# q in one piece ahead of the sums of squares, and half a power table, a scan and its entries on GpSimd

## The chip, the cores and the metric

The kernel runs on all 8 cores of one Trainium2 chip, as one launch. Each core computes 64 of the 512 tokens and streams all weights for itself; no core waits for another. The metric is the device time of the slowest core, in microseconds.

## The reference

One layer of an encoder in float32: a norm, one wide projection into u, q, k, v and two gates, a state-space mixer on u, a windowed attention on q, k, v, a gated merge, and a feed-forward part. Cut to what matters:

```python
proj = rms_norm(x, norm1_g) @ w_in            # u 1024, q 1024, k 128, v 128, gates 2 x 2048
# s5_mixer: 64 groups of 16 channels, 64 complex states each
a = exp(lam * dt)                             # one complex power base per group and state
x_ = einsum('gpc,blgc->blgp', b_bar, u)       # input of the recurrence
h = scan(h_t = a * h_{t-1} + x_t)             # over the tokens
y = einsum(c_re, h_re) - einsum(c_im, h_im) + d_skip * u
z = gelu(y); y_a = z * sigmoid(z @ w_glu + b_glu)
# attention: 16 heads, 2 kv heads, keys of the own and the previous chunk of 64, ALiBi bias, sink
y_b = softmax(q k^T / 8 + bias, sink) v
x = x + (sigmoid(gate_a) * (y_a @ w_a) + sigmoid(gate_b) * (y_b @ w_b)) @ w_o
h2 = rms_norm(x, norm2_g)
x = x + (silu(h2 @ w_gate) * (h2 @ w_up)) @ w_down
out = rms_norm(x, normf_g)
```

## The kernel before

**Streams and units.** The weights other than u's come as 210 units of 1 MB ([128, 2048] floats), in the order of the list UNITS: q0 (8 units), kv (2), g0 to g3 (the gates, 8 each), b0 and b1 (w_b, 4 each), l0 (w_glu, 4), a0 and a1 (w_a), o0 and o1 (w_o), F0 to F10 (gate and up), then w_down. They lie in a ring of places in SBUF, 16 at first and a few more later (GROWS). SP issues one DMA for each unit (line 390), in order. Where the place was in use, SP first waits until units_done says that TensorE is through with the unit that lay there, some 14 units before. From unit 54 on (CLOSE) SP also waits until the third unit before has landed (FLIGHT), so three are outstanding; before that as many as places allow. TensorE takes a stream's part "g1:2-3" as one pair of units: eight matmuls, 16 in the records (line 1001, which is inside stream()), and then counts two units done.

**Before the streams.** u is computed for 512 tokens with split operands, 16 steps of k of 24 matmuls (line 979) into eight PSUM banks. In the last step the eight tiles are finished one by one; after the fourth tile (i == 3) stands the first pair of q0, then the sums of squares of x (lines 1045 to 1049), on which the norm's root and every scaled eviction wait, and then the last four tiles.

**The list ORDER.** It is one list of steps, and each engine walks it and does its own part of each step. The names: "u_turn" transposes the own tokens' u. "tab0" to "tab7" transpose the power table of a (on TensorE, line 1131), 4 groups of states each; "past0" to "past7" (TensorE line 1145, VectorE lines 771 to 776) sum the earlier 448 tokens into 4 states per group with these tables. "power1" is the second half's power table, made on VectorE by doubling (double(), lines 345 to 348: four instructions for each doubling, in blocks of groups): the first half's is made during u. "b_turn" transposes b_bar, "bu0" to "bu7" (TensorE line 1120) multiply it with the own u; GpSimd masks u for it into u_bd (line 458), which has two buffers. "spread0/1" copies powers into a_dup on GpSimd (lines 435 and 438). "scan0", "scan1" run the recurrence over 8 steps of 8 blocks at once for each half of the groups (complex_add, lines 156 to 159), "join" combines the past, "entry" steps over the blocks, "fix" adds the entries, and "y0", "y1" (line 1191) multiply by c. After y1 come the gelu and zz, which l0 needs. "scores", "exps", "probs", "values", "yb" are the attention. "turn X" evicts stream X and transposes it. Tables, u_bd, scans and entries all meet through semaphores: power_ready, bd_ready, own_in, dup_ready, past_ready, entry_ready, fixed.

An instruction on VectorE that reads what the one before it wrote waits for a semaphore of its own (class Chain, mine). Both engines' chains are strictly in order.

## Time and profile before

| | us |
|---|---|
| median of 3 runs (723.8 to 724.71) | 724.04 |
| the profiled execution as a whole | 730.18 |
| its span on the slowest core, core 6 | 728.4 |
| fastest core in it, core 4 | 720.7 |
| TensorE matmuls busy on core 6 | 602.2 |
| VectorE busy | 200.9 |
| ScalarE busy | 107.5 |
| GpSimd busy | 22.7 |

The page is of core 6; a view of another core says so. A row of a timeline gives the start in us from the span's start, the duration, the engine, the line, the operation, what it writes and reads, and how many records are merged in it. TensorE's own clock is granted by a throttle; 1.00 is 2.4 GHz, and a share between 0.5 and 1 in a window is a mixture of the two levels. A DMA issue's time to landing is counted from SP's issue to the last of its bytes.

### The profile page before, as it was taken

Reading aid. Unit: us, or ns where it says so; the run is one execution under the profiler, and the core shown is the slowest. Engines: PE = TensorE matmul, PEld = TensorE weight load, DVE = VectorE, ACT = ScalarE, POOL = GpSimd, SP = SyncE. Lnnn points to the kernel's source line nnn. Section 1 sums busy time; section 2 is a strip of 40 time slices with the busy share of each in tenths; the row PEclk is TensorE's granted clock in tenths of the full one; section 3 lists DMA queues with packets and bytes.
Section 4 is the critical chain, followed back from the end, with each engine's and each line's share of the span. In section 5 each row is a group of like instructions: output and inputs, shape, how many; then the busy total and the mean of one; then the engine's idle time right before and its main releaser. Section 6 shows DMA issues by size and latency. Waiting matters only on the chain.

```text
span 728.4 us, 7766 instructions; the slowest of 8 cores (720.7 to 728.4 us)
## 1 busy us (share of the span) xinstructions
PE 602.2 (83%) x3173; PEld 281.9 (39%) x3173; DVE 200.9 (28%) x421; ACT 107.5 (15%) x196; POOL 22.7 (3%) x35
## 2 busy tenths in 40 slices
PE   9999999999979288998987787777787777878664
PEld 7888847534434123332242222222222222224332
DVE  4987411599999711000000000000000000000001
ACT  5544441242121000011010000000000000001000
POOL 0000003032010000000000000000000000000000
PEclk9999999999989789887787778979777888788999
DMA  8999999999997999999999999999999999999995
GB/s 226 283 262 338 342 345 319 337 338 343 341 328 260 321 315 322 339 343 338 345 338 337 339 343 342 338 340 338 343 344 328 336 344 340 348 341 327 338 336 170
DMA packets 44754, 236.65 MB, mean 325 GB/s; under 512 B 6416, under 2 KB 15760, under 8 KB 17840
## 3 DMA queue, kind: packets, MB, share of 16 engines
q1 hardware_dynamic: 43648, 233.85, 96.1%
q10 hardware_dynamic: 864, 1.72, 0.7%
q0 software_dynamic: 208, 0.59, 0.4%
q8 instruction: 25, 0.41, 0.2%
q14 instruction: 9, 0.07, 0.0%
HBM read 235.56 MB, written 0.52 MB: 324 GB/s over the span
## 4 chain that ended last, share of the span: by engine, by line
DMA 54%; PE 30%; DVE 13%; issue 1%; ACT 1%; SPq 0%; DVEq 0%
DMA ring<-w_d 19%; DMA ring<-w_U 17%; DMA ring<-w_G 17%; PE acc L1001 14%; PE side L979 6%; DVE tmp L156 3%; PE turn L979 3%; PE acc L979 3%; DVE own L157 2%; DVE own L159 2%; PE side L1145 1%; DVE power L345 1%; DVE b_tmp L346 1%; DMA w_raw<-w_u 1%; PE side L1131 1%
## 5 line engine op out<-in xcount | busy, mean ns | idle before, releaser
L1001 PE MATMUL acc<-ring,xg 128*64 128x512 f32 x1024 | 272.7, 683 | 53.5 <-DMA ring<-w_U 52.2
L1001 PEld LDWEIGHTS acc<-ring,xg 128*64 128x64 f32 x1024 | 84.9, 153 | 219.8 <-issue 218.6
L944 DVE SCALAR_TENSOR_TENSOR s_c<-s_b,turn 128x256 f32<-128x256 f32 x11 | 4.6, 421 | 237.8 <-ACT s_b L637 237.8
L1001 PE MATMUL acc<-ring,m_t 128*64 128x512 f32 x176 | 49.8, 720 | 15.4 <-DMA ring<-w_d 13.9
L1005 PE MATMUL acc<-ring,m_t 128*64 128x256 f32 x352 | 44.5, 399 | 20.0 <-DMA ring<-w_d 19.8
L1005 PEld LDWEIGHTS acc<-ring,m_t 128*64 128x64 f32 x352 | 25.1, 141 | 38.7 <-DMA ring<-w_d 26.3
L1001 PEld LDWEIGHTS acc<-ring,m_t 128*64 128x64 f32 x176 | 15.5, 159 | 48.9 <-issue 47.2
L1001 PE MATMUL acc<-ring,mrg 128*64 128x512 f32 x128 | 33.0, 681 | 1.5 <-DVE mrg L934 1.5
L906 DVE SCALAR_TENSOR_TENSOR g_sb<-acc,resid 128x256 f32<-128x256 f32 (+1 forms) x3 | 1.5, 514 | 116.8 <-PE acc L1001 63.9
L546 ACT ACTIVATE g_sb<-acc,col 128x512 f32<-128x512 f32 x11 | 7.6, 686 | 159.8 <-PE acc L1001 158.1
L696 DVE TENSOR_TENSOR w_low<-w_raw,wk_hi 128x1024 fp32r<-128x1024 f32 x16 | 19.6, 1225 | 17.9 <-ACT wk_hi L496 15.7
L1225 PEld LDWEIGHTS turn<-ident,g_sb 128*128 128x128 f32 x100 | 11.1, 146 | 25.6 <-issue 17.9
L1225 PE MATMUL turn<-ident,g_sb 128*128 128x128 f32 x100 | 17.7, 302 | 3.4 <-ACT g_sb L546 2.9
L979 PE MATMUL side<-w_low,xk_hi 128*128 128x512 f32 x64 | 20.2, 391 | 0.1
L979 PE MATMUL side<-wk_hi,xk_hi 128*128 128x512 f32 x64 | 20.1, 391 | 0.0
L979 PE MATMUL side<-wk_hi,x_low 128*128 128x512 f32 x64 | 20.0, 389 | 0.0
L1001 PEld LDWEIGHTS acc<-ring,mrg 128*64 128x64 f32 x128 | 10.1, 153 | 22.7 <-issue 21.0
L1001 PE MATMUL acc<-ring,ya 128*64 128x512 f32 x64 | 15.9, 654 | 2.2 <-DVE ya L926 2.2
L496 ACT ACTIVATE wk_hi<-w_raw 128x1024 fp32r<-128x1024 f32 x15 | 15.7, 1049 | 5.8 <-DMA w_raw<-w_u 5.8
L488 ACT ACTIVATE xk_hi<-x_raw,vecs 128x512 fp32r<-128x512 f32 x16 | 11.6, 722 | 33.1 <-PE side L979 33.0
L1001 PE MATMUL acc<-ring,yb 128*64 128x512 f32 x64 | 14.4, 597 | 0.7 <-ACT yb L600 0.7
L156 DVE TENSOR_TENSOR tmp<-tmp,a_dup 128x512 f32<-128x512 f32 (+1 forms) x30 | 14.2, 473 | 0.9
(224 smaller groups left out, 545.8 us busy)
## 6 DMA issues: line engine op xcount, KB each, us to landing
ring<-w_G SPq DMA_DIRECT2D x44, 1024.0 KB, 9.2
ring<-w_U SPq DMA_DIRECT2D x44, 1024.0 KB, 9.1
ring<-w_d SPq DMA_DIRECT2D x43, 1024.0 KB, 9.2
ring<-w_g SPq DMA_DIRECT2D x32, 1024.0 KB, 18.8
ring<-w_o SPq DMA_DIRECT2D x16, 1024.0 KB, 9.6
ring<-w_q SPq DMA_DIRECT2D x8, 1024.0 KB, 20.2
ring<-w_b SPq DMA_DIRECT2D x8, 1024.0 KB, 23.4
ring<-w_a SPq DMA_DIRECT2D x8, 1024.0 KB, 9.3
```

What stands on the lines that cost most here:

```text
L156: mine(v.tensor_tensor(t, prev.unsqueeze(2).to_broadcast(shape), a.unsqueeze(1).to_broadcast(shape), ALU.mult))
L157: mine(v.tensor_tensor(into, cur, t[:, :, 0], ALU.add))
L159: return v.tensor_tensor(by_part, by_part, t[:, :, 1].rearrange("p n (r g) -> p n r g", r=2)[:, :, ::-1, :], ALU.add)
L345: mine.count(v.tensor_tensor(power[:, gs, :, new], power[:, gs, :, old], a_re, ALU.mult))
L488: run(xk_hi[k % 2][:, :], x_of(x_raw, k), ACT.Copy, scale=vecs[:, k:k + 1]).then_inc(xhi_ready, 1)
L496: run(w_hi, w_of(w_raw, k), ACT.Copy).then_inc(whi_ready, 1)
L546: run(g_sb[nb % 2][:, :], acc[nb % 2][:, :], ACT.Copy, scale=scale).then_inc(g_ready, 1)
L696: v.tensor_tensor(w_of(w_low, k), w_of(w_raw, k), wk_hi[k % 2][:, :].bitcast(F32).rearrange("p (c n) -> p c n", n=P), ALU.subtract).then_i ...
L979: return mm(u_bank[i][:, :], x, w, start=start, stop=stop)
L1001: ins = mm(acc[nb % 2][rows, :], still[job[0]][:, k, :], k_tiles(ring[PLACE[us[e]]], NB)[:, j, :], **flags)
L1005: ins = mm(acc[nb % 2][rows, 0:NB // 2], still[job[0]][:, k, :], w, **flags)
L1225: ins = flip(turned_into[:, i], g_sb[nb % 2][:, P * i:P * i + P], ident[:, :])
```

## The change

Three things are changed.

First, all four pairs of q0 are streamed inside u's last k, after the fourth tile, instead of the first pair alone. "kv" now stands ahead of "u_turn".

Second, GpSimd takes over work of VectorE. In its step "tab1" it makes the power table of the first 8 of the second half's 16 groups (half of them, 44 instructions in blocks of at most 256 elements), while VectorE makes the other 8 in "power1". Tab4 and tab5 wait for GpSimd's part (power_low), tab6 and tab7 for VectorE's. GpSimd also does scan1 (in halves of four blocks), join1 and entry1, and fix1 on VectorE waits for entry1_ready. The negation of half of c_pad moves from GpSimd to ScalarE, and the first two u_bd are made in the step "kv". The entries of the two halves have buffers of their own, so join1 no longer waits for fix0.

Third, ORDER is new between the streams: the second half's tables and past steps come two streams earlier, bu0 and bu1 ahead of g1, scores and probs about two pairs earlier.

```diff
-ORDER = ["q0:0-1", "q0:1-4", "u_turn", "kv", "tab0", "g0:0-1", "turn q0", "past0", "tab1", "g0:1-2", "past1", "tab2", "g0:2-3", "past2", "tab3",
-         "g0:3-4", "past3", "b_turn", "power1", "g1:0-1", "turn g0", "bu0", "bu1", "g1:1-2", "bu2", "bu3",
...
+ORDER = ["q0:0-4", "kv", "u_turn", "tab0", "g0:0-1", "turn q0", "past0", "tab1", "g0:1-2", "past1", "tab2", "g0:2-3", "past2", "tab3",
+         "g0:3-4", "past3", "b_turn", "power1", "bu0", "bu1", "g1:0-1", "turn g0", "bu2", "bu3", "g1:1-2", "tab4", "scan0 1-4", "bu4", "bu5",
...
+                elif step == "tab1":
+
+                    pool.wait_ge(tab_done, 4)
+                    pool.wait_ge(dup_ready, 8)
+                    m = HP // 2
+                    mine(v.tensor_copy(power[:, 0:m, :, POS - 2], lam[:, 8:10, HP:HP + m].rearrange("p r g -> p g r")))
+                    for n in (1, 2, 4, 8, 16, 32, 64):
+                        wide = min(m, P // n)
+                        for g0 in range(0, m, wide):
+                            double(v, mine, p_pool, n, g0, g0 + wide)
+                    v.memset(col[:, 2:3], 0.0).then_inc(power_low, 1)
...
-                    elif ct >= 2:
+                    if ct >= 2:
                         pool.wait_ge(bu_done, ct - 1)
+                        own_rows(ct)
...
+                elif step == "scan1":
+
+                    pool.wait_ge(own_in, 8)
+                    pool.wait_ge(dup_ready, 16)
+                    by_four = p_pool[:, :].rearrange("p (n q w) -> p n q w", q=2, w=2 * HP)
+                    for s in range(1, L):
+                        for m in (0, MO // 2):
+                            ms = slice(m, m + MO // 2)
+                            mine(complex_add(v, mine, own[1][:, s, ms], own[1][:, s - 1, ms], a_dup[:, 1, 0], MO // 2, by_four))
+                elif step == "join1":
+
+                    pool.wait_ge(past_ready, 8)
+                    join(v, mine, 1, p_pool)
+                elif step == "entry1":
+
+                    enter(v, mine, 1, p_pool, entry1_ready)
...
+                elif step == "skip":
+                    act.wait_ge(c_here, 16)
+                    run(c_pad[:, 1], c_pad[:, 1], ACT.Copy, scale=-1.0).then_inc(c_ready, 1)
...
-                    for n in (1, 2, 4, 8, 16, 32):
-                        double(v, mine, b_tmp, n, 0, HP)
-                    for g0 in (0, HP // 2):
-                        double(v, mine, b_tmp, 64, g0, g0 + HP // 2)
+                        double(v, mine, tmp, n, HP // 2, HP)
+                    for g0 in (HP // 2, HP * 3 // 4):
+                        double(v, mine, tmp, 64, g0, g0 + HP // 4)
...
-                            stream("q0", 0, 1)
+                            stream("q0", 0, KT // UK)
...
-                    pe.wait_ge(power_ready, 1 + ct // 4)
+                    pe.wait_ge(*((power_ready, 1) if ct < 4 else (power_low, 1) if ct < 6 else (power_ready, 2)))
```

Where the instructions stand now. In the rows below, lines of the kernel after are 40 higher than those of before, so L1041 is the same line as L1001 in before; side, acc and turn are PSUM banks, and ring_NN is one place of the ring (ring_49 and ring_50 hold q0's first pair, ring_55 and ring_56 its last).

TensorE at u's last k, before: the end of the first pair of q0, the squares, the first matmul of the fifth tile.

```order
L1001 MATMUL acc<-ring_49,xg 64x512
L1001 MATMUL acc<-ring_50,xg 64x512
L1045 MATMUL side<-sq_all,ones 128x64
L1046 MATMUL side<-ones,sq_all 64x1
L1047 MATMUL side<-ones,sq_all 64x1
L1045 MATMUL side<-sq_all,ones 128x64
L1046 MATMUL side<-ones,sq_all 64x1
L1047 MATMUL side<-ones,sq_all 64x1
L1049 MATMUL side<-ones,sq_all 128x1 x4
```

And after, at the same place.

```order
L1041 MATMUL acc<-ring_55,xg 64x512
L1041 MATMUL acc<-ring_56,xg 64x512
L1085 MATMUL side<-sq_all,ones 128x64
L1086 MATMUL side<-ones,sq_all 64x1
L1087 MATMUL side<-ones,sq_all 64x1
L1085 MATMUL side<-sq_all,ones 128x64
L1086 MATMUL side<-ones,sq_all 64x1
L1087 MATMUL side<-ones,sq_all 64x1
L1089 MATMUL side<-ones,sq_all 128x1 x4
```

The last of the four pairs of q0 now runs right ahead of the squares; three pairs were moved up past them.

TensorE between the third and the last pair of g1 (the pair in ring_57 and ring_58 is the last), before:

```order
L1001 MATMUL acc<-ring_55,xg 64x512
L1001 MATMUL acc<-ring_56,xg 64x512
L1120 MATMUL side<-u_bd_139,b_t 64x256 x4
L1120 MATMUL side<-u_bd_140,b_t 64x256 x4
L1001 MATMUL acc<-ring_57,xg 64x512
L1001 MATMUL acc<-ring_58,xg 64x512
```

And after:

```order
L1041 MATMUL acc<-ring_55,xg 64x512
L1041 MATMUL acc<-ring_56,xg 64x512
L1185 MATMUL side<-u_past_125,v_t 64x64 x16
L1171 MATMUL side<-ident,power 128x128 x8
L1160 MATMUL side<-u_bd_139,b_t 64x256 x4
L1160 MATMUL side<-u_bd_140,b_t 64x256 x4
L1041 MATMUL acc<-ring_57,xg 64x512
L1041 MATMUL acc<-ring_58,xg 64x512
```

past4 (L1185) and tab5 (L1171) now stand ahead of the pair of bu steps; tab4 stands one pair earlier, which the rows don't show, and this bu pair is the fourth where it was the third.

GpSimd around the first u_bd, before (L458 is u_bd):

```order
L438 TENSOR_SCALAR a_dup<-power 128x16
L458 TENSOR_TENSOR u_bd_139<-u_turned,mask 128x256
L458 TENSOR_TENSOR u_bd_140<-u_turned,mask 128x256
L458 TENSOR_TENSOR u_bd_139<-u_turned,mask 128x256
L458 TENSOR_TENSOR u_bd_140<-u_turned,mask 128x256
L458 TENSOR_TENSOR u_bd_139<-u_turned,mask 128x256
```

And after (L468 is u_bd; L345 to L348 are the doubling):

```order
L462 TENSOR_SCALAR a_dup<-power 128x16
L468 TENSOR_TENSOR u_bd_139<-u_turned,mask 128x256
L468 TENSOR_TENSOR u_bd_140<-u_turned,mask 128x256
L488 COPY power<-lam 128x16
L345 TENSOR_TENSOR power<-power 128x16
L346 TENSOR_TENSOR p_pool<-power 128x16
L347 TENSOR_TENSOR power<-power,p_pool 128x8
L348 TENSOR_TENSOR power<-power,p_pool 128x8
```

The third u_bd follows only after the 44 instructions of the half table, whose end is this:

```order
L345 TENSOR_TENSOR power<-power 128x4x64
L346 TENSOR_TENSOR p_pool<-power 128x256
L347 TENSOR_TENSOR power<-power,p_pool 128x2x64
L348 TENSOR_TENSOR power<-power,p_pool 128x2x64
L493 MEMSET col 128x1
L468 TENSOR_TENSOR u_bd_139<-u_turned,mask 128x256
```

## Rows read from the trace of the kernel before

**Rows 1.** The page's slices, 18.2 us each: granted clock in tenths, GB/s moved.
```profile
PEclk9999999999989789887787778979777888788999
...
GB/s 226 283 262 338 342 345 319 337 338 343 341 328 260 321 315 322 339 343 338 345 338 337 339 343 342 338 340 338 343 344 328 336 344 340 348 341 327 338 336 170
```

**Rows 2.** The page's chain that ended last, shares of the span by engine.
```profile
DMA 54%; PE 30%; DVE 13%; issue 1%; ACT 1%; SPq 0%; DVEq 0%
```

**Rows 3.** Windows of core 0; last three columns: granted clock, DMA share, GB/s.
```profile
100.00:110.00 10.00, 10.00 (x48) 3.96 (x48) 1.46 (x4) 5.14 (x8) 0.00 (x0) 1.00 0.88 316
110.00:120.00 10.00, 10.00 (x130) 8.19 (x128) 0.00 (x0) 0.60 (x1) 0.00 (x0) 1.00 1.01 297
...
160.00:170.00 10.00, 10.00 (x50) 3.44 (x48) 9.66 (x15) 2.12 (x4) 5.88 (x9) 0.81 0.91 322
170.00:180.00 10.00, 10.00 (x52) 4.32 (x50) 8.82 (x23) 4.24 (x8) 0.80 (x2) 0.81 0.90 268
...
270.00:280.00 10.00, 7.06 (x26) 2.21 (x26) 2.07 (x3) 1.23 (x2) 0.00 (x0) 0.75 0.97 299
```

**Rows 4.** The same of core 3.
```profile
100.00:110.00 10.00, 10.00 (x43) 4.14 (x43) 0.75 (x2) 5.14 (x8) 0.00 (x0) 0.89 0.88 299
110.00:120.00 10.00, 10.00 (x120) 7.64 (x118) 0.00 (x0) 0.60 (x1) 0.00 (x0) 1.00 0.98 315
```

**Rows 5.** The same of core 6.
```profile
100.00:110.00 10.00, 10.00 (x48) 3.74 (x48) 1.01 (x4) 5.14 (x8) 0.00 (x0) 1.00 1.00 351
110.00:120.00 10.00, 10.00 (x136) 8.42 (x132) 0.00 (x0) 0.60 (x1) 0.00 (x0) 1.00 1.02 306
```

**Rows 6.** TensorE's timeline, core 6: start us, us, what (the page's core).
```profile
92.34 3.65 PE L1001 MATMUL acc<-ring,xg 128*64 128x512 f32 x16
...
101.16 10.52 PE L1001 MATMUL acc<-ring,xg 128*64 128x512 f32 x48
...
136.43 1.10 PE L1145 MATMUL side<-u_past,v_t 128*64 128x64 f32 x32
137.46 1.09 PE L1131 MATMUL side<-ident,power 128*128 128x128 f32 x8
...
165.55 1.94 PE L1120 MATMUL side<-u_bd,b_t 64*64 64x256 f32 x16
```

**Rows 7.** TensorE's timeline, core 0: the past step ahead of g2's last part.
```profile
195.24 1.25 PE L1145 MATMUL side<-u_past,v_t 128*64 128x64 f32 x32
```

**Rows 8.** Units issued at 160:164, us to landing: core 0 (also 174:190), 3, 6.
```profile
ring<-w_g SPq DMA_DIRECT2D x2, 1024.0 KB, 6.7
...
ring<-w_b SPq DMA_DIRECT2D x4, 1024.0 KB, 9.0
...
ring<-w_g SPq DMA_DIRECT2D x2, 1024.0 KB, 9.7
...
ring<-w_g SPq DMA_DIRECT2D x2, 1024.0 KB, 15.6
```

**Rows 9.** Spans and granted clocks of the cores.
```profile
core 0: 726.5 us, clock 0.877
...
core 3: 723.0 us, clock 0.871
...
core 6: 728.4 us, clock 0.880
```

**Rows 10.** VectorE's timeline, core 6: start of the second table, of scan0, of join0.
```profile
145.64 0.18 DVE L784 COPY power<-lam 128x32 f32<-128x32 f32 x1
...
165.03 0.69 DVE L156 TENSOR_TENSOR tmp<-own,a_dup 128x512 f32<-128x512 f32 x1
...
176.94 0.27 DVE L804 TENSOR_TENSOR tmp<-past,a_dup 128x64 f32<-128x64 f32 x1
```

**Rows 11.** GpSimd's timeline, core 6: u_bd beside an idle and a busy VectorE.
```profile
126.21 1.17 POOL L458 TENSOR_TENSOR u_bd<-u_turned,mask 128x256 f32<-128x256 f32 x2
...
156.67 1.40 POOL L458 TENSOR_TENSOR u_bd<-u_turned,mask 128x256 f32<-128x256 f32 x1 [0.15 <-PE side L1120]
```

More of the change, by code:

```diff
@@ L352, in scratch, with join, enter @@
             return (tmp if of is None else of)[:, 0:n * 4 * HP].rearrange("p (n q w) -> p n q w", q=2, w=2 * HP)
-        entry = tmp[:, 2 * TOK * MO - 2 * HP * MO:].rearrange("p (m w) -> p m w", w=2 * HP)
+        entry1 = at("entry1", [P, MO, 2 * HP], 172.5)
+        entry = (tmp[:, 2 * TOK * MO - 2 * HP * MO:].rearrange("p (m w) -> p m w", w=2 * HP), entry1)
+        def join(v, mine, h, scratch_):
+            tile = [past[:, HP * h:HP * h + HP, :, k].rearrange("p g r -> p r g") for k in range(QT)]
+            first = entry[h][:, 0, :].rearrange("p (r g) -> p r g", r=2)
+            t = scratch_[:, 0:4 * HP].rearrange("p (q r g) -> p q r g", q=2, r=2)
+            a = a_dup[:, h, 8].rearrange("p q (r g) -> p q r g", r=2)
+            for k in range(1, QT):
+                into = first if k == QT - 1 else tile[k]
+                mine(v.tensor_tensor(t, tile[k - 1].unsqueeze(1).to_broadcast([P, 2, 2, HP]), a, ALU.mult))
+                mine(v.tensor_tensor(into, tile[k], t[:, 0], ALU.add))
+                mine(v.tensor_tensor(into, into, t[:, 1, ::-1, :], ALU.add))
+        def enter(v, mine, h, scratch_, ready):
+            for m in range(MO - 1):
+                ins = complex_add(v, mine, own[h][:, L - 1, m:m + 1], entry[h][:, m:m + 1], a_dup[:, h, 7], 1,
+                                  scratch(1, scratch_), into=entry[h][:, m + 1:m + 2])
+                if m < MO - 2:
+                    mine(ins)
+            ins.then_inc(ready, 1)
         block = ctx.enter_context(nc.Block())
@@ L440, in spread, with own_rows @@
                                         sign, None, ALU.mult).then_inc(dup_ready, 1)
+            def own_rows(ct):
+                v.tensor_tensor(u_bd[ct % 2][:, :, :], u_turned[:, ct:ct + 1, :].to_broadcast([P, GT, TOK]),
+                                mask[:, :].unsqueeze(2).to_broadcast([P, GT, TOK]), ALU.mult).then_inc(bd_ready, 1)
             for step in ORDER:
@@ L449, in _ @@
                     spread(0)
+                    pool.wait_ge(ut_ready, 1)
+                    pool.wait_ge(mask_ready, 1)
+                    for ct in range(2):
+                        own_rows(ct)
[9 more added lines that the diff above has]
+                    v.memset(col[:, 2:3], 0.0).then_inc(power_low, 1)
@@ L460, in _ @@
                 elif step == "spread1":
+                    pool.wait_ge(power_low, 1)
                     pool.wait_ge(power_ready, 2)
                     spread(1)
-                elif step == "skip":
-                    pool.wait_ge(c_here, 16)
-                    v.tensor_scalar(c_pad[:, 1], c_pad[:, 1], -1.0, None, ALU.mult).then_inc(c_ready, 1)
+                elif step == "scan1":
[11 more added lines that the diff above has]
+                    enter(v, mine, 1, p_pool, entry1_ready)
@@ new lines, in _ @@
+                elif step == "join0":
+                    dve.wait_ge(past_ready, 4)
+                    dve.wait_ge(dup_ready, 8)
+                    join(v, mine, 0, tmp)
+                elif kind == "scan0":
+                    dve.wait_ge(own_in, 4)
+                    dve.wait_ge(dup_ready, 8)
+                    for s in range(*map(int, rest.split("-"))):
+                        mine(complex_add(v, mine, own[0][:, s], own[0][:, s - 1], a_dup[:, 0, 0], MO, scratch(MO)))
+                elif step == "entry0":
+                    enter(v, mine, 0, tmp, entry_ready)
+                    dve.wait_ge(entry_ready, 1)
@@ L824, in _ @@
                 elif kind.startswith("fix"):
                     h = int(kind[-1])
+                    if h:
+                        dve.wait_ge(entry1_ready, 1)
                     for s in range(*map(int, rest.split("-"))):
-                        ins = complex_add(v, mine, own[h][:, s], entry, a_dup[:, h, s], MO, scratch(MO))
+                        ins = complex_add(v, mine, own[h][:, s], entry[h][:, :, :], a_dup[:, h, s], MO, scratch(MO))
                         if s < L - 1:
```

44 lines of the change are left out of this document (6 added, 38 removed), and 9 rows, old and new, of the table ORDER.

## Prediction

> **What bounds the kernel now.** I read the page's slices first, then the cores, then windows of the DMA rate, then TensorE's and the queue's rows. From the fourth slice on the GB/s row stands mostly between 335 and 348 [rows 1], and the chain that ended last is 54% landings of weight units, TensorE only 30% [rows 2]. So the kernel is a stream of 1 MB weight units at some 340 GB/s, and its end is the last landing plus a fixed tail. TensorE, VectorE and GpSimd matter only where they hand ring slots back too late, so that SP has nothing outstanding. Those places are dips in a core's own windows. (The slice with 260 is none: there SP begins, by its code, to hold back each unit until the third before it has landed.) Core 0 has 316 and 297 GB/s at 100 to 120 us, 322 and 268 at 160 to 180, and 299 at 270 to 280 [rows 3]. Core 3 has only the first one, 299 and 315 [rows 4]; core 6 hardly that, 351 and 306 [rows 5]. Against 340, ten microseconds at 316 and ten at 297 are (24 + 43) / 340 x 10 = 2.0 us lost on core 0; core 3 loses 1.9 and core 6 0.7 there. The dip at 160 to 180 costs core 0 (18 + 72) / 340 x 10 = 2.6 us.
>
> Why core 0 alone has the second dip: its TensorE was busy without a pause, and its granted clock is 0.81 in 160 to 180 [rows 3], between the two levels of 1.2 and 2.4 GHz, while core 6's PEclk digit is 9 until the slice at 200 us [rows 1]. A past step that takes 1.10 us on core 6 takes 1.25 on core 0 [rows 6, 7]. The reserve of the queue is the time from issue to landing: for units issued at 160 to 164 us it is 6.7 us on core 0, 9.7 on core 3 and 15.6 on core 6 [rows 8]. Core 0's 6.7 us is what a pair takes with next to nothing ahead of it; what a core has above that is how late its TensorE may be without loss. The spans are 726.5 us on core 0, 723.0 on core 3 and 728.4 on core 6 [rows 9].
>
> **q streamed in one piece.** Before, units 0 and 1 were released by the 16 records after u's fourth tile, and the other six only by the 48 records at 101.16 us, 10.52 us long [rows 6]. Now these 48 run ahead of the sums of squares and the last four tiles, which took from 92.34 + 3.58 = 95.9 to 101.16 us, 5.2 us [rows 6]. So six slots come back 5.2 us earlier, just where all cores are short of issued units. No TensorE work is added. Everything behind the squares (root, scales, evictions of u) comes 10.5 us later, but kv, whose matmuls need none of that, is now ahead of u_turn and covers it; the same work stands ahead of tab0 as before. The move costs nothing and saves between 0 and the whole dip. I take nearly all of it: 2.0 us on core 0, 1.9 on core 3, 0.7 on core 6, at that place.
>
> **The new order of TensorE's steps.** Ahead of g1's last part now stand, beyond what stood there, one pair of bu steps (1.94 us), tab4, past4 and tab5. With 137.46 - 136.43 = 1.03 us from start to start, for a tab as for a past, that is 1.9 + 3 x 1.03 = 5.0 us at full clock [rows 6]. Ahead of g2's third part it is past5 to past7, tab6 and tab7: 5 x 1.03 = 5.2 us at full clock, and on core 0 5.2 x 1.25 / 1.10 = 5.9 us [rows 6, 7]. Each ring slot from g1's last part to g2's last is thus handed back 5 to 6 us later. In between nothing gives that back, since TensorE has no idle time there in which to catch up [rows 3]. Core 6 has 15.6 - 6.7 = 8.9 us of reserve and loses nothing. Core 3 has 3.0, which the early gain does not enlarge (earlier landings against later issues make it smaller), so it comes out 5.0 - 3.0 = 2.0 us late: 723.0 + 2.0 = 725.0, no matter. Core 0 has between 0 and 9.0 - 6.7 = 2.3 us, by its own later issues [rows 8]; I take 1.2, the middle, and so a delay of 5.9 - 1.2 = 4.7 us. Its early gain of 2.0 us is void, because its landings at 176 to 200 us are timed by TensorE's releases and not by what came earlier.
>
> **GpSimd and VectorE.** VectorE's second table runs from 145.64 to 165.03 us, 19.4 us, and scan0 from there to 176.94, 11.9 us [rows 10]. Half of the table leaves some 10.8 us (half the elements, the same fixed cost of the small doublings), and scan1, as long as scan0, goes with the 30 small instructions of join1 and entry1 (0.25 us each, by the 0.27 of [rows 10]), so VectorE is relieved of about 8.6 + 11.9 + 7.5 = 28 us. GpSimd's half is 44 two-input instructions: 14 of 256 elements, 16 of 128, 14 smaller, in 22 ordered steps. Low bound: a 256-element one took 1.17 / 2 = 0.585 us beside an idle VectorE [rows 11]; 14 x 0.585 + 16 x 0.33 + 14 x 0.25 and 0.1 for each ordering wait (estimates between that row and nothing) is 19 us. High bound: the same instruction took 1.40 us beside a busy VectorE [rows 11], 5.5 ns an element, and 6,096 elements make 33 us, 36 with the waits. It starts when tab1 is done: tab3 ends at 137.46 + 1.03 = 138.5 us [rows 6], and tab1 two rounds of a part, a past and a tab before it (3.6 + 1 + 1), about 127.4. That is a stretch in which VectorE mostly idles, so I take the low end and a little: 20 us, done near 148. Queued behind it on GpSimd are u_bd for bu2 and bu3; TensorE wants these at 138.5 + 3.6 (g0's last part) + 1.0 (past3) + 2.0 (b_turn) + 1.9 (bu0, bu1) + 3.6 (g1's first part) + 0.6 (turn) = 151.2 us. So it is hidden by 3 us, and from there on each microsecond is a microsecond of TensorE.
>
> scan1, join1 and entry1 on GpSimd: 42 instructions of 128 and 256 elements and 30 small ones from about 169 us, 22 + 3 + 7 = 32 us uncontended, 45 contended, so done at 201 to 214; VectorE wants entry1 at about 214, behind probs and skip. Hidden, just. The instructions of scan1 run beside a busy VectorE, and slow it by some per cent, which I put on probs.
>
> The idle gaps of TensorE behind g3 shrink: by the sums above VectorE is through some 15 us sooner, and y1, which waited for it, comes about 5 us earlier (behind TensorE's own later order). A new wait comes at probs, which now stands ahead of g3's second part: by the same kind of sum TensorE is there near 200 us and VectorE's probs near 208, so four units are freed near 222 instead of 205 to 208. At that point eight to ten units are outstanding, and I price it at 0, at most 2 us. What the earlier y1 buys is core 0's dip at 270 to 280: 41 / 340 x 10 = 1.2 us [rows 3].
>
> The GPSIMD Engine Reference of the Trainium skill, section 3, gives a two-input add of 2048 elements as 4497 ns on GpSimd against 2293 on VectorE, and advises against elementwise work there. An estimate by it is 6,096 x 2.2 = 13.4 us and dispatch for the half table. By that rule, the row of 0.585 us for 256 elements agrees. Its section 1 says that GpSimd shares its way into memory with VectorE when the latter has two inputs from there; the step from 0.585 to 1.40 us in [rows 11] agrees with that too.
>
> **The sum.** Core 0: 726.5 + 5.9 - 1.2 - 1.2 = 730.0 us. Core 6: 728.4 - 0.7 = 727.7. The slowest was 728.4 and becomes 730.0, +1.6 us. The profiled execution took 730.18 us as a whole for its span of 728.4, and the median of the runs shown is 724.04, 6.1 below it; I add the difference alone: 725.6 us.
>
> **Rivals.**
> (a) The early gain stays: no core loses its clock at 150 us, or the reserve is enough. Then every core is like core 6 or better, 0.7 to 2.0 us faster and the dip at 270 gone: 722.7 (724.04 - 1.3). It decides wherever the reserve is more than the 5.0 us of lateness. For it: core 6 kept full clock to 200 us [rows 1] and has 8.9 us of reserve. Against it: even core 3 had only 3.0 us of reserve for 5.0 of lateness.
> (b) Nothing to measure: the slowest core is one like core 6, whose stream never ran dry, and the others' changes stay below it: 724.0. For it: core 6 is the slowest of the profile by 1.9 us, and gains only 0.7.
> (c) GpSimd holds TensorE at bu2. With the mean of the two bounds, 28 us, the table ends at 155 and u_bd a microsecond later: bu2 waits 5 us, every unit from g1's second part on is late by that too, and on core 0 all of it adds: 725.6 + 5 = 730.6; with the high bound 12 us, 738. It decides from 151 us. For it: the 1.40 us of [rows 11]; against: VectorE's long idle stretches until 145.6 us.
>
> **How the numbers follow.** A measurement of this kernel can tell about 0.2%, 1.45 us, from no change. My forecast, TensorE's releases late on cores of reduced clock: chance 0.40, 725.6 us, own range 724.5 to 728.5, of which two thirds are slower than the bound. (a) 0.25, (b) 0.20, (c) 0.15. Slower: 0.27 + 0.15 = 0.42; the same: 0.20 + 0.13 = 0.33; faster: 0.25. The range reaches from (a)'s 722 to 732, within (c), and leaves out the rest of (c) and a larger gain.
>
> **What would show it.** Right: windows at 100 to 120 us at 335 GB/s or more on all cores; SP's issues for the six slots 5 us earlier; g1's last part ending at 170.6 us at full clock instead of 165.6; a dip in GB/s at 165 to 200 us on cores of reduced clock, deeper than before and perhaps on core 3 too, with issue to landing of 6 to 9 us; the GpSimd table 19 to 24 us long and no wait of TensorE at bu2; a wait of 5 to 10 us at probs; y1 some 5 us earlier. Wrong: no dip at 165 to 200 anywhere (then (a)), or a wait of TensorE for u_bd with the rate falling at 155 to 175 us (then (c)).

## The result, and the profile after

The kernel got slower: 740.55 us in the median of four executions (735.76 to 761.73) against 724.0. The ratio is 1.0192, with a 95% interval of 1.014 to 1.0245, so about 14 us. A second measurement on another chip gave 1.0173 (1.0151 to 1.0195), 12.5 us. The forecast was 725.6 us in a range of 722 to 732. Slower had its largest chance, 0.42, but the size is wrong by 11 to 15 us, and the time lies outside the range. (The median of four holds one execution in a slower state, with two cores over 3% longer than the others; the ratios, here and below, leave such executions out. Chips differ, so all kernels below are compared by their ratio to the kernel before on the same chip, and "us" of a ratio are its part of 724.)

The page of the profile after (core 0), granted clock and GB/s in slices of 18.5 us; it answers to [rows 1]:

```profile
PEclk9999999888676867999999999999999999989999
...
GB/s 222 297 291 348 345 334 338 346 229 197 298 246 319 299 342 325 325 343 340 344 332 338 340 342 340 346 323 351 344 338 341 331 339 343 342 342 339 342 326 196
```

Slices four to eight are full, which they were not quite before. The loss is between 148 and 223 us: 229, 197, 298, 246. From 260 us on the rate is that of before, and little of the loss is won back. The spans, as in [rows 9]:

```profile
core 0: 741.8 us, clock 0.907
...
core 3: 733.8 us, clock 0.860
...
core 6: 728.6 us, clock 0.935
```

Windows of core 3 (busy time of PE, PEld, DVE, ACT, POOL, then granted clock, DMA share, GB/s). In the same stretches the kernel before had 331, 345, 339, 341 and 320 GB/s:

```profile
160.00:170.00 10.00, 10.00 (x104) 5.22 (x102) 9.55 (x17) 3.07 (x6) 6.85 (x12) 1.00 0.68 252
170.00:180.00 10.00, 8.32 (x91) 4.83 (x87) 9.62 (x15) 3.02 (x6) 8.84 (x15) 1.00 0.90 292
180.00:190.00 10.00, 3.17 (x16) 0.86 (x12) 9.24 (x23) 0.33 (x1) 8.81 (x16) 0.77 1.02 319
190.00:200.00 10.00, 5.82 (x44) 3.16 (x46) 8.75 (x17) 0.00 (x0) 5.71 (x11) 0.55 0.47 164
200.00:210.00 10.00, 10.00 (x70) 4.09 (x66) 8.45 (x17) 3.65 (x18) 8.20 (x24) 1.00 0.83 292
```

There are two dips: a shallow one at 160 to 180 us and a deep one at 190 to 200. Cores 2 and 4 to 7 look like core 3. On cores 0 and 1, whose granted clock is 0.81 from 140 to 190 us, the first dip is the deep one (core 0: 170, 222, 211 and 256 GB/s from 150 to 190 us), and a second follows at 200 to 210 (232). On core 3 TensorE is idle ahead of the deep one, 6.8 of 10 us. What it waits for there, between 140 and 260 us (total, times, longest):

```profile
PE side L1185 <- DVE prods L831: 12.7, 2, 11.0
PE side L1204 <- DVE prob L891: 7.0, 1, 7.0
PE side L1231 <- DVE own L158: 3.9, 1, 3.9
```

L1185 are the past steps (L1145 before). They wait for their bank of PSUM, side[3], until VectorE has read the step before out of it. Before, this wait was 1.1 us on core 3. The wait of 11.0 us is that of past7 on cores 2 to 7; on cores 0 and 1 it is 7.4. TensorE's timeline on core 3:

```profile
165.96 3.65 PE L1041 MATMUL acc<-ring,xg 128*64 128x512 f32 x16
...
179.52 3.65 PE L1041 MATMUL acc<-ring,xg 128*64 128x512 f32 x16
194.18 1.98 PE L1185 MATMUL side<-u_past,v_t 128*64 128x64 f32 x32 [11.01 <-DVE prods L831]
195.91 5.17 PE L1041 MATMUL acc<-ring,xg 128*64 128x512 f32 x16
```

The part at 179.52 is g2's second, that at 195.91 its third. In the kernel before the third part is this row:

```profile
179.29 3.65 PE L1001 MATMUL acc<-ring,xg 128*64 128x512 f32 x16
```

Each time is counted from the start of its own execution, and the difference is 16.6 us. The third part's last matmul gives SP the next two slots: from 186 us on its first issue on core 3 is at 201.1 us.

And why VectorE is late. Its timeline on core 3 at join0 and entry0 (start, duration):

```profile
178.44 0.51 DVE L365 TENSOR_TENSOR tmp<-past,a_dup 128x64 f32<-128x64 f32 x1
...
186.01 0.63 DVE L155 TENSOR_TENSOR tmp<-tmp,a_dup 128x64 f32<-128x64 f32 x1
...
187.79 0.73 DVE L156 TENSOR_TENSOR tmp<-own,tmp 128x32 f32<-128x32 f32 x1
...
191.69 0.73 DVE L156 TENSOR_TENSOR tmp<-own,tmp 128x32 f32<-128x32 f32 x1
...
192.69 0.69 DVE L828 TENSOR_TENSOR prods<-side,bb 128x512 f32<-128x512 f32 x1
```

Beside it GpSimd's scan1, same core:

```profile
185.78 0.78 POOL L155 TENSOR_TENSOR p_pool<-own,a_dup 128x256 f32<-128x256 f32 x1
...
187.76 0.72 POOL L155 TENSOR_TENSOR p_pool<-own,a_dup 128x256 f32<-128x256 f32 x1
...
191.65 0.72 POOL L155 TENSOR_TENSOR p_pool<-own,a_dup 128x256 f32<-128x256 f32 x1
```

An instruction of 32 elements takes 0.73 us on VectorE. It ends at 187.79 + 0.73 = 188.52, and GpSimd's ends at 187.76 + 0.72 = 188.48. The next pair ends at 192.42 and 192.37, and the pair ahead (64 elements on VectorE) at 186.64 and 186.56. So in these pairs VectorE's small instruction lasts until GpSimd's long one has ended. Not every one is stretched: each step of entry0 has three instructions (L155, L156, L158), and the third keeps its 0.19 us all seven times. join0 and entry0 together last from 178.44 to 192.69, 14.3 us; in the kernel before they took 2.4 and 5.0, with the products of a past step between them. Now past6's products (L828) stand behind both, and past7 on TensorE behind those.

GpSimd's half table, which I had feared more, did as forecast. On core 0 it starts at 127.79 us; on core 3 it is done at 147.1, with u_bd for bu2 right behind, and no bu step waits:

```profile
147.12 0.10 POOL L493 MEMSET col<- 128x1 f32 x1
147.18 1.19 POOL L468 TENSOR_TENSOR u_bd<-u_turned,mask 128x256 f32<-128x256 f32 x2
```

### The profile page after: what moved, and what is told of

It is laid out like the page before. It is cut to its first block, busy times and chain, and to the rows that moved or that the text cites. A ratio compares the mean times of both kernels' runs of the same rounds, so it can differ in the third digit from the quotient of the medians.

```text
span 741.8 us, 7833 instructions; the slowest of 8 cores (728.6 to 741.8 us)
## 1 busy us (share of the span) xinstructions
PE 591.6 (80%) x3173; PEld 282.9 (38%) x3173; DVE 185.2 (25%) x370; ACT 109.3 (15%) x197; POOL 71.2 (10%) x152
## 4 chain that ended last, share of the span: by engine, by line
DMA 52%; PE 38%; DVE 8%; issue 1%; ACT 1%; SPq 0%; DVEq 0%
PE acc L1041 19%; DMA ring<-w_d 19%; DMA ring<-w_U 18%; DMA ring<-w_G 15%; PE side L1019 6%; PE turn L1019 3%; PE acc L1019 3%; DVE tmp L155 2%; PE side L1185 1%; DVE own L156 1%; PE side L1160 1%; DVE own L158 1%; PE turn L1265 1%; PE side L1171 1%; PE side L1231 1%
## 5 line engine op out<-in xcount | busy, mean ns | idle before, releaser
L1041 PE MATMUL acc<-ring,xg 128*64 128x512 f32 x1024 | 265.0, 667 | 73.2 <-DMA ring<-w_U 72.3
L1041 PEld LDWEIGHTS acc<-ring,xg 128*64 128x64 f32 x1024 | 84.4, 152 | 234.0 <-issue 232.6
L1041 PE MATMUL acc<-ring,m_t 128*64 128x512 f32 x176 | 45.0, 657 | 20.9 <-DMA ring<-w_d 19.4
L1045 PEld LDWEIGHTS acc<-ring,m_t 128*64 128x64 f32 x352 | 24.9, 140 | 36.5 <-DMA ring<-w_d 24.3
L1041 PEld LDWEIGHTS acc<-ring,m_t 128*64 128x64 f32 x176 | 15.1, 150 | 50.2 <-issue 48.5
L1041 PE MATMUL acc<-ring,mrg 128*64 128x512 f32 x128 | 27.9, 594 | 1.5 <-DVE mrg L974 1.5
L1041 PE MATMUL acc<-ring,ya 128*64 128x512 f32 x64 | 15.9, 654 | 2.2 <-DVE ya L966 2.2
L1041 PE MATMUL acc<-ring,yb 128*64 128x512 f32 x64 | 17.5, 703 | 0.0
L1185 PE MATMUL side<-u_past,v_t 128*64 128x64 f32 x256 | 10.8, 251 | 7.4 <-DVE prods L831 7.4
L1041 PEld LDWEIGHTS acc<-ring,mrg 128*64 128x64 f32 x128 | 9.0, 137 | 19.0 <-issue 17.3
```

The source lines that it names most:

```text
L1041: ins = mm(acc[nb % 2][rows, :], still[job[0]][:, k, :], k_tiles(ring[PLACE[us[e]]], NB)[:, j, :], **flags)
L1045: ins = mm(acc[nb % 2][rows, 0:NB // 2], still[job[0]][:, k, :], w, **flags)
L1185: ins = mm(out_[64 * h:64 * h + 64, n0:n0 + QT * GC], v_t[:, g, r, 64 * h:64 * h + 64], u_past[ct // 4][:, :, c0:c0 + GC], start=True, sto ...
```

## The experiments

Theory A: GpSimd's scan1 stretches VectorE's small instructions, past7 waits, slots come late. Theory B: the new order of TensorE's steps alone makes the slots late. The first four kernels ran on one chip, the next three and the changed kernel again on a second, the last four on a third. ORDER is the list of all engines' steps, so "TensorE's order" here means the new list as a whole, VectorE's place in it included.

**q0 alone.** The kernel before, and

```
-ORDER = ["q0:0-1", "q0:1-4", "u_turn", "kv", "tab0",
+ORDER = ["q0:0-4", "kv", "u_turn", "tab0",
-                            stream("q0", 0, 1)
+                            stream("q0", 0, KT // UK)
```

> The kernel before with q0 streamed in one piece behind u's fourth tile and kv ahead of u_turn, and nothing else. Theory A (the loss of 14 us comes from VectorE: GpSimd's scan1 stretches its small instructions, past6's products stand behind entry0, TensorE waits 7 to 11 us at past7): this part is innocent, 722 to 724.5 us, with windows of 100 to 120 us at 330 GB/s or more on every core. Theory B (TensorE's order alone hands slots back too late, whatever VectorE does): the same here, 722 to 724.5. Rival C (moving q0 forward lets the queue run out later and costs the rest): 730 us or more, with a new dip at 150 to 200 us.

Measured: ratio 0.9996 (0.9984 to 1.0007), no change. At 100 to 120 us five cores have 330 GB/s or more (core 0 still has 284 and 321), and then at 160 to 180 us there is a dip that cores 2 to 7 did not have before. Core 4:

```profile
100.00:110.00 10.00, 10.00 (x57) 5.14 (x54) 0.68 (x2) 0.32 (x1) 0.00 (x0) 0.99 0.99 342
110.00:120.00 10.00, 10.00 (x98) 9.10 (x99) 1.55 (x4) 5.14 (x8) 0.00 (x0) 0.84 1.00 334
160.00:170.00 10.00, 10.00 (x62) 3.90 (x60) 9.69 (x14) 3.83 (x9) 5.83 (x8) 1.00 0.89 283
170.00:180.00 10.00, 10.00 (x84) 5.12 (x82) 9.28 (x22) 2.97 (x7) 1.54 (x4) 1.00 0.97 320
```

Rival C falls. The move is innocent, and worth nothing that the measurement can tell.

**scan1 waits for entry0.** The changed kernel, and on GpSimd

```
                     pool.wait_ge(own_in, 8)
                     pool.wait_ge(dup_ready, 16)
+                    pool.wait_ge(entry_ready, 1)
```

> The kernel after, except that GpSimd begins scan1 only when VectorE's entry0 is done. TensorE's order is untouched. Theory A: join0 and entry0 on VectorE take 7.5 us together again (14 us in the changed kernel on core 3), TensorE's wait at past7 falls from 7 to 11 us to under 4, and the kernel to 727 to 733 us; scan1, join1 and entry1 end some 10 us later, near 225, and y1 may take back a part of it. Theory B: TensorE's steps stand in the same order, so slots come back as late as now: 737 us or more.

Measured: 1.0096 (1.0079 to 1.0113), 7.0 us. Half of the loss is gone with TensorE's order untouched. entry0's instructions are back at 0.19 to 0.23 us. Core 3's waits:

```profile
PE side L1205 <- DVE prob L892: 11.3, 1, 11.3
...
PE side L1186 <- DVE prods L832: 3.2, 1, 3.2
```

past7 waits 3.2 us instead of 11.0, and theory A's range of 727 to 733 us is met (731.0). But scan1 now runs beside fix0 on VectorE, whose additions of 256 elements (L158) take 0.83 us instead of 0.42, and probs waits 11.3 us instead of 7.0. The contention is moved, not removed, and so is the dip. Core 3 has 337 GB/s at 190 to 200 us, and then, while g3's second part comes only at 216.5 us, behind probs:

```profile
220.00:230.00 10.00, 10.00 (x50) 3.29 (x46) 3.60 (x7) 0.60 (x1) 5.40 (x20) 1.00 0.62 214
```

**scan1 on VectorE.** The changed kernel, with scan1, join1 and entry1 in VectorE's branch (same instructions) and

```
-"join0", "entry0", "scan1", "g2:0-1",
+"join0", "entry0", "g2:0-1",
...
-"past7", "join1", "entry1", "fix0 0-2",
+"past7", "fix0 0-2",
...
-"probs", "g3:1-2", "skip", "values", "yb", "g3:2-4", "y0", "fix1 0-4",
+"probs", "g3:1-2", "scan1 1-4", "skip", "values", "yb", "scan1 4-8", "g3:2-4", "y0", "join1", "entry1", "fix1 0-4",
```

> The kernel after with scan1, join1 and entry1 on VectorE, behind probs (scan1) and behind y0 (join1, entry1); GpSimd keeps half the table. TensorE's order is untouched. Theory A: with GpSimd quiet from 175 us on, join0 and entry0 take 7.5 us together, the wait at past7 is under 4 us and slots come back in time up to g3; VectorE has 20 us more work ahead of y1, which may come 5 to 10 us later than now and cost 0 to 5 us: 727 to 735 us. Theory B: 738 us or more, and no less a dip at 190 to 200 us than now.

Measured: 1.0037 (1.0022 to 1.0052), 2.7 us. Core 3's windows, to be held against those of the changed kernel above:

```profile
160.00:170.00 10.00, 10.00 (x86) 4.92 (x84) 9.55 (x17) 3.98 (x9) 5.49 (x9) 1.00 0.78 298
170.00:180.00 10.00, 10.00 (x110) 5.79 (x108) 9.28 (x25) 3.35 (x6) 0.00 (x0) 1.00 0.76 257
180.00:190.00 10.00, 6.73 (x52) 2.72 (x50) 9.16 (x28) 0.00 (x0) 0.00 (x0) 0.84 0.99 295
190.00:200.00 10.00, 10.00 (x72) 4.36 (x70) 8.22 (x17) 2.67 (x14) 0.00 (x0) 0.99 1.00 336
```

The time is a little under theory A's range (726.7 by the ratio, where it had 727 to 735). The deep dip at 190 to 200 us is gone, the shallow one at 160 to 190 stays, at a granted clock of 1.00 up to 180. The shallow dip belongs to TensorE's order and the deep one to GpSimd beside VectorE. With scan1 back on VectorE, y1 waits 3.9 us, as in the changed kernel, so the 20 us of work more on VectorE cost nothing there.

**entry0 behind past7.** The changed kernel with join0 and entry0 later in the order:

```
-"join0", "entry0", "scan1", "g2:0-1",
+"scan1", "g2:0-1",
...
-"past7", "join1", "entry1", "fix0 0-2",
+"past7", "join1", "entry1", "join0", "entry0", "fix0 0-2",
```

> The kernel after with join0 and entry0 behind past6 and past7 on VectorE; GpSimd's scan1 runs beside them as now, and TensorE's order is untouched. Theory A, in the form that the wait for the bank of past7 is what costs, not the slow instructions as such: the wait at past7 falls under 2 us though the small instructions stay at 0.5 to 0.8 us, and the kernel to 727 to 733 us. Theory B: 737 us or more. If A holds only by way of VectorE's whole backlog (later fixes and products are late by as much), then 735 to 740 with a longer wait at probs or y0.

Measured: 1.0165 (1.0148 to 1.0181), 11.9 us, hardly less than the change itself. The wait at past7 is gone, and another has come, at the transposes of g2 on core 3:

```profile
PE turn L1265 <- ACT g_sb L600: 12.6, 1, 12.6
PE side L1204 <- DVE prob L891: 6.5, 1, 6.5
...
PE side L1185 <- DVE prods L831: 1.7, 1, 1.7
```

ScalarE's eviction g_sb stands in its order behind exps, exps behind VectorE's part of the scores, and that now behind entry0. g3's second part starts at 222.4 us, and the deep dip is there now:

```profile
220.00:230.00 10.00, 9.50 (x40) 4.21 (x42) 2.33 (x5) 2.74 (x4) 0.00 (x0) 0.79 0.32 103
```

So the third form of theory A holds (735.9 us by the ratio, in its 735 to 740): what costs is VectorE's whole backlog, and it reaches TensorE by whichever door is next.

**Half a table on GpSimd, old order.** q0 in one piece, GpSimd's half table, scan1 and the rest on VectorE, and the order of TensorE's steps of the kernel before. Against that kernel's order:

```
-"q0:0-1", "q0:1-4", "u_turn", "kv",
+"q0:0-4", "kv", "u_turn",
```

> q0 in one piece, half the table on GpSimd, and otherwise the TensorE order and the VectorE work of the kernel before (scan1, join1 and entry1 on VectorE). What is left of the loss when scan1 is on VectorE is 0.37% (726.5 us against 723.95). Theory A1, the new TensorE order makes that rest by handing slots back 5 us later at 165 to 190 us: gone here, 722 to 724.5 us, windows of 160 to 190 us as with q0 moved alone (280 to 320 GB/s, not 235 to 300). Theory A2, GpSimd's half table makes it: still 726 to 727.5. Besides, VectorE is through some 8 us sooner, so y1 waits 0 to 3 us instead of 9.8; that buys nothing where the queue is full.

Measured: 0.9992 (0.998 to 1.0004). A1 holds: the 2.7 us of the kernel above come from TensorE's order, and the half table costs nothing. One expectation was wrong: y1 still waits 6.5 us on core 0 and 10.0 on core 3. VectorE's saved 8 us of table lie ahead of steps that wait for TensorE, so they don't reach y1.

**All of GpSimd's work, old order.** As the last, with GpSimd's scan1, join1 and entry1 of the changed kernel, placed so:

```
-"spread1", "scan0 4-8",
+"spread1", "scan1", "scan0 4-8",
...
-"past7", "g3:1-2",
+"past7", "join1", "entry1", "g3:1-2",
```

> The kernel after with the TensorE order of the kernel before (q0 in one piece): GpSimd keeps half the table, scan1 (begun behind its copies of the second table), join1 and entry1. Theory A (GpSimd beside VectorE is what costs, by what VectorE's products wait behind): scan1 now runs beside scan0, join0 or entry0, and past4 to past6 meet a VectorE that is some 5 to 9 us behind, so a new wait of TensorE of 3 to 8 us comes at one of the past steps, and 728 to 735 us. Theory B (the new TensorE order is needed for the loss): 722 to 725 us, no wait of TensorE over 3 us up to 200 us.

Measured: 0.9996 (0.9983 to 1.0009). Theory A, as I had stated it, fails here: it had 728 to 735 us, and the ratio gives 723.7. The contention is all there: VectorE's join0 additions take up to 0.76 us, entry0's products of 64 elements 0.43 on average. A wait of TensorE at past6 is there as well, 3.8 us, longer than theory B had allowed, yet the GB/s stay up. Core 3's wait and windows:

```profile
PE side L1186 <- DVE prods L832: 3.8, 1, 3.8
```

```profile
180.00:190.00 10.00, 7.56 (x66) 3.45 (x62) 9.28 (x23) 1.09 (x2) 8.83 (x16) 1.00 1.00 349
```

Neither cause alone makes the loss. The order alone costs 2.7 us, GpSimd's work alone nothing, both together 12.5 to 14.

**One input instead of two.** The changed kernel with scan1's three instructions replaced. This kernel leaves the scan of the second half out, so its output is not the layer's; it is here for its time alone:

```
-mine(complex_add(v, mine, own[1][:, s, ms], own[1][:, s - 1, ms], a_dup[:, 1, 0], MO // 2, by_four))
+mine(v.tensor_scalar(by_four, own[1][:, s - 1, ms].unsqueeze(2).to_broadcast(shape), 0.5, None, ALU.mult))
+mine(v.tensor_scalar(cur, cur, 0.5, None, ALU.mult))
+mine(v.tensor_scalar(cur, cur, 0.5, None, ALU.mult))
```

> The kernel after, but each of scan1's instructions on GpSimd has one input instead of two (a product with 0.5, of as many elements, in the same order); so scan1 is not computed. Theory L (a VectorE instruction with two inputs from SBUF waits for GpSimd's current one, whatever its kind): join0 and entry0 stay at 0.5 to 0.8 us an instruction, 14 us together on core 3, and the kernel at 735 to 740. Theory T (only two-input instructions of GpSimd hold VectorE): the small instructions are back at 0.19 to 0.27 us, join0 and entry0 at 7.5 us together, the wait at past7 at 3 us, and the kernel at 726 to 729 us. If GpSimd's instructions are simply shorter so, a value between, with scan1 under 20 us.

Measured: 1.0068 (1.0044 to 1.0092), 4.9 us, where the changed kernel has 12.5 on the same chip. On GpSimd these instructions are no shorter (887 ns for 256 elements against 805 for the product with two inputs), so its length doesn't explain it. Grouped lines of VectorE, core 3, 145 to 220 us (count, busy, mean ns), first of this kernel:

```profile
L156 DVE TENSOR_TENSOR tmp<-own,tmp 128x32 f32<-128x32 f32 x7 | 2.0, 290 | 0.2
L155 DVE TENSOR_TENSOR tmp<-tmp,a_dup 128x64 f32<-128x64 f32 x7 | 1.9, 274 | 0.2
...
L365 DVE TENSOR_TENSOR tmp<-past,a_dup 128x64 f32<-128x64 f32 x3 | 0.9, 302 | 0.1
```

and of the changed kernel on the same chip:

```profile
L156 DVE TENSOR_TENSOR tmp<-own,tmp 128x32 f32<-128x32 f32 x7 | 4.0, 578 | 0.2
L155 DVE TENSOR_TENSOR tmp<-tmp,a_dup 128x64 f32<-128x64 f32 x7 | 3.1, 439 | 0.2
L365 DVE TENSOR_TENSOR tmp<-past,a_dup 128x64 f32<-128x64 f32 x3 | 2.1, 686 | 0.1
```

and of the kernel before:

```profile
L157 DVE TENSOR_TENSOR tmp<-own,tmp 128x32 f32<-128x32 f32 x7 | 1.3, 192 | 0.2
L156 DVE TENSOR_TENSOR tmp<-tmp,a_dup 128x64 f32<-128x64 f32 x7 | 1.6, 224 | 0.2
L804 DVE TENSOR_TENSOR tmp<-past,a_dup 128x64 f32<-128x64 f32 x3 | 0.8, 269 | 0.1
```

join0 and entry0 together take 8.7 us on core 3 with one input, 14.3 in the changed kernel and 7.4 in the kernel before. So theory T holds for most of it: what holds VectorE is mainly GpSimd's two-input instruction. With one input the join0 products keep 33 of the 417 ns that they were longer, the entry0 ones 50 of 215, the entry0 additions 98 of 386. The wait at past7 is 5.1 us, not 3, so a rest stays.

**The changed kernel again.**

> The changed kernel once more, on the chip on which the others are compared: 736 to 738 us by the four undisturbed executions of 735.8 to 737.5 that it had beside one of 743.6; wait at past7 7 to 11 us. If 743.6 is the common case instead, 740 us or more.

Measured: 1.0173 (1.0151 to 1.0195), past7 waits 11.0 us on cores 0, 3 and 6, and the window of 190 to 200 us has 167 to 202 GB/s on the eight cores. By its ratio this is 736.5 on the scale of 724.0: the first case of the expectation. Here every core has a mean clock of 0.930 or more, and the loss is the same within the intervals, so a lower mean clock is not the cause.

**A late TensorE by itself.** Two kernels: the one before with extra matmuls of the form of a streamed part ahead of g2's second part, 32 in the first and 64 in the second.

```
-"tab4", "g2:1-2",
+"tab4", "pad", "g2:1-2",
...
+                elif step == "pad":
+                    pe.wait_ge(*free[1])
+                    for i in range(32):
+                        e = i % 2
+                        mm(side[1][64 * e:64 * e + 64, :], xg[:, 1, i % 8, :],
+                           xg[:, 1, 0:8, :].rearrange("p k t -> p (k t)"), start=True, stop=True)
```

> The kernel before with 32 extra matmuls of the form of a streamed part on TensorE, right ahead of g2's second part (where the changed kernel waits at past7 and where slots come back late): 2 x 3.58 = 7.2 us more of TensorE, nothing else. It prices a late TensorE by itself. By the reserve that I read from issue to landing (9.7 - 6.7 = 3.0 us on core 3, 9.0 - 6.7 = 2.3 on core 0), 4 to 5 us are lost: 728 to 729 us, a ratio of about 1.006. If the queue has no reserve at all there, 7 us: 731, 1.010. If the reserve is larger, as the kernel with the old order and all of GpSimd's new work says (a wait of 3.9 us at a past step, ratio 0.9996), 724 to 726, up to 1.003.

> The same with 64 extra matmuls, 14.3 us of TensorE: what the changed kernel's later order (5 us) and its wait at past7 beyond that of scan1 on VectorE (12.7 - 3.3 = 9.4 us) make together. Theory R (nothing but TensorE's lateness against one fixed reserve sets the loss): the first 7 us and the second 7 us differ by the reserve, and the second 7.2 us cost 7.2 us in full; 731 to 736 us, a ratio of 1.011 to 1.017, near the changed kernel's 1.017 to 1.019, with one window of 10 us at 160 to 210 GB/s near 200 us. Rival: under 1.008, and then something else than lateness of TensorE costs time in the changed kernel (a lower rate for all cores, or the clock).

The pads are twice as long as the expectations say: a part shows as 16 records but is 8 matmuls, so 32 matmuls are four parts. TensorE's timelines on core 3, first of the smaller, then of the larger:

```profile
175.12 13.95 PE L1102 MATMUL side<-xg 128*64 128x512 f32 x64 [0.31 <-ACT v_t L577]
```

```profile
173.53 27.69 PE L1102 MATMUL side<-xg 128*64 128x512 f32 x128 [0.31 <-ACT v_t L577]
```

Measured: 1.0115 (1.0087 to 1.0144), 8.3 us for 13.95 us of lateness, and 1.0329 (1.0285 to 1.0372), 23.8 us for 27.7. The reserve is 13.95 - 8.3 = 5.6 us, or 27.7 - 23.8 = 3.9, so about 5; the second 13.7 us cost 15.5, in full. The queue runs empty as in the changed kernel. Core 3 of the larger:

```profile
180.00:190.00 10.00, 10.00 (x50) 3.41 (x48) 0.00 (x0) 0.00 (x0) 0.00 (x0) 1.00 0.33 114
190.00:200.00 10.00, 10.00 (x50) 3.34 (x48) 0.00 (x0) 0.00 (x0) 0.00 (x0) 1.00 0.01 2
```

Here VectorE and GpSimd are idle, and the clock is 1.00. Lateness of TensorE is enough to make such a loss, without any contention, and theory R holds at this place.

**The second half's bu steps later.** To win what the early q0 seemed to give back: bu4 and bu5 behind g1's last part, bu6, bu7 and spread1 behind turn g1, once in the q0-alone kernel and once with all of GpSimd's work.

```
-"g1:2-3", "bu4", "bu5", "scan0 1-4", "g1:3-4", "bu6", "bu7", "spread1", "scan0 4-8", "join0", "g2:0-1", "turn g1", "tab4",
+"g1:2-3", "scan0 1-4", "g1:3-4", "bu4", "bu5", "scan0 4-8", "join0", "g2:0-1", "turn g1", "bu6", "bu7", "spread1", "tab4",
```

> q0 in one piece as in the kernel that moved it alone, and the four bu steps of the second half (bu4 to bu7, which only scan1 needs) moved from ahead of g1's third and last parts to behind them: two ahead of g2's first part, two behind it. Slots of g1's last two parts come back 2 to 4 us earlier, in the dip that the early q0 has at 160 to 180 us on all cores (280 to 320 GB/s). If the gain of q0 was given back there, the dip shrinks and the kernel comes to 721.5 to 723 us where the kernel before has 724, ratio 0.997 to 0.999. If the end is set elsewhere (the rate of the last 400 us), no change, ratio 0.999 to 1.001.

> The same move of bu4 to bu7 in the kernel with the old order and all of GpSimd's new work (half a table, scan1, join1, entry1). Beside the smaller dip at 160 to 180 us y1 comes some 6 us earlier, which fills dips at 260 to 280. If both count: 720.5 to 723, ratio 0.996 to 0.999; if the contention of scan1 with scan0 and entry0 costs as much as y1 gives, ratio 0.999 to 1.002.

Measured: 1.003 (0.9996 to 1.0064) and 1.0016 (0.9975 to 1.0057). The dip did go, on core 4 of the first:

```profile
160.00:170.00 10.00, 10.00 (x58) 3.66 (x56) 9.62 (x16) 2.45 (x6) 4.93 (x8) 1.00 0.99 333
170.00:180.00 10.00, 8.73 (x82) 4.97 (x83) 9.25 (x23) 4.25 (x9) 1.37 (x3) 1.00 0.99 333
```

and the time did not. A dip of 1 to 3 us that all cores lose ahead of 180 us, or don't, is not seen in the end. No kernel here beats the one before.

## Why the prediction was wrong, and where it was right

**q0 in one piece.** Right in its place: on the changed kernel's core 0 the windows of 100 to 120 us have 333 and 336 GB/s against 316 and 297 in [rows 3], and all cores have 329 or more. Its worth, 0.7 to 2.0 us in rival (a), is not seen in the time; the run of q0 alone says 0.9996.

**TensorE's later order.** The lateness of 5.0 us was right to a few tenths. On core 6 g1's last part starts at 166.79 and ends 3.6 us on, at 170.4; it was forecast at 170.6 instead of 165.6. Counted from the start of g0's first part, it is 4.6 us later than before on core 6 and on core 3. The reserve was read wrongly. I took it from issue to landing in [rows 8] and gave core 6 8.9 us, core 3 3.0 and core 0 1.2. In the changed kernel units issued at 160 to 164 us land after 6.5 us on core 3, and after 6.0 on core 6, so that all cores are dry there, at full clock too. With q0 alone moved, such units land after 7.9 us on core 3 and 10.6 on core 6, where the kernel before had 9.7 and 15.6. So the early q0 seems to take part of that time away, and issue to landing in one execution was no measure of the reserve. The order by itself costs 2.7 us (the kernel with scan1 on VectorE) where the forecast had 1.6 for the whole and 4.7 for core 0: this term had the right sign and about the right size, for a reason that was too narrow. The lower granted clock, on which the forecast rested, is not needed for it: core 3 has its dip at 1.00. Where the clock was 0.81, on core 0 of the profiled execution, the dip did come where the forecast had put it, and deeper (170 to 256 GB/s at 150 to 190 us). That core is the slowest there, 741.8 us against 733.8 on core 3. The loss of the median does not hang on it, as the changed kernel measured again shows.

**VectorE and scan1: the step that failed.** "The instructions of scan1 run beside a busy VectorE, and slow it by some per cent, which I put on probs." On core 3 join0 and entry0 take 14.3 us instead of 7.4, so the slowing is near a factor of two, since they are many small two-input instructions, and most of them wait for one of GpSimd's of 0.45 to 0.8 us. And it doesn't fall on probs first but on past7: entry0 now stands ahead of past6's products in VectorE's order, and the bank they free is what past7 waits for. That wait, 11.0 us and 1.68 before it on core 3, was in no term of the sum. It is the order and the contention together: in the old order past6 waits 3.8 us with the same contention, and TensorE has the time.

**The sum again, with what the runs showed.** Executions start their streams some microseconds apart, so I count on core 3 from the start of g0's first part to that of g2's third. In the kernel before, in the one with q0 alone and in both with the old order this is 56.9 us.

| kernel | g2's third part late, us | lost, us | difference |
|---|---|---|---|
| scan1 on VectorE | 8.4 | 2.7 | 5.7 |
| one input | 11.0 | 4.9 | 6.1 |
| smaller pad | 14.1 | 8.3 | 5.8 |
| changed | 18.6 | 12.5 to 13.9 | 4.7 to 6.1 |
| larger pad | 27.8 | 23.8 | 4.0 |

One reserve of 4 to 6 us fits all five. It does not fit the other two: with scan1 waiting the part is 8.3 us late and 7.0 are lost, and with entry0 behind past7 it is 6.6 late and 11.9 are lost. There the rate falls at 220 to 230 us instead, where g3's second part is 19.5 and 23.7 us late, behind the waits at the transposes of g2 and at probs. So a late probs does cost time, though I had priced it at 0, at most 2 us: the late part there, less what was lost, leaves 12.5 and 11.8 us. In the changed kernel g3's second part is 24.9 us late, and 24.9 - 12 is again about 13. The wait of 11.0 us at past7 stands in the lateness of both places. Which of the two sets the end of the changed kernel, no run here separates; on core 3 its queue is empty at the first (164 GB/s at 190 to 200 us), and has 295 and 281 GB/s at 220 to 240.

**The other steps.** GpSimd's half table took 20 us and was hidden (forecast 20, hidden by 3): right, and rival (c) did not come. GpSimd's scan1 to entry1 ended at 213 us on core 3, within the forecast 201 to 214. The wait at probs was forecast at 5 to 10 us and is 5.6 to 7.0. y1 was to come 5 us earlier and comes at 256.05 us on core 3, later than before, since everything ahead of it is late; its own wait did shrink, from 9.7 to 3.9. The dip of core 0 at 270 to 280 us is gone there (340 GB/s instead of 299), which can't be seen in the time. Rivals (a) and (b) needed cores on which the queue does not run dry; there was none.

**GpSimd's price for VectorE.** VectorE's instructions with an input from PSUM (prods<-side) take 691 and 414 ns in the kernel before and in the changed one alike; the ones stretched have two inputs from SBUF. The page "SBUF — State Buffer" of the Trainium skill, section "Who interferes with whom", states that a VectorE instruction with two SBUF inputs contends with a GpSimd instruction that reads SBUF, and that the pair of ports they share is an exclusive lock. By that rule the stretched rows (0.73 beside 0.72 us) agree, and the forecast would have had many of entry0's instructions at GpSimd's length instead of "some per cent". Of a one-input instruction of GpSimd that reads SBUF the same rule would make as long a wait; here the trace shows less, 290 ns on average instead of 578, and the measurement decides.

Two things stay open. Why 1 to 3 us of dip ahead of 180 us, had or not had by most cores, don't show in the end was not found. And what the one-input instructions of GpSimd still cost VectorE (98 ns in an addition of 32 elements) has no explanation here.

## What to carry to other kernels

Work that is moved to GpSimd is not free for VectorE: look at which VectorE instructions will run beside it, and if they are small, with two inputs in SBUF, most of them can last as long as GpSimd's own (here 30 of them took 14.3 us instead of 7.4). Then follow who stands behind them in VectorE's order, up to a PSUM bank or a buffer that TensorE takes; what that wait makes TensorE late, less the queue's reserve, is the price, and a kernel can have more than one such place. Two edits that each fit into the same reserve don't fit together, and a single execution's issue-to-landing time is a poor measure of it: a few microseconds of extra matmuls at the place measure it directly.
